# Second attention in groups of four heads: value products of 512 columns, seven buffers of exponentials

## The chip, the cores and the metric

The program runs on one core of a Trainium2 chip. The metric is the device time of one execution in microseconds; the median of three runs of the kernel before is 2198.72 us (2196.76 to 2199.47). Lower is better.

## The reference

Two transformer blocks on 1024 tokens of width 1024, all in float32. The first mixes a windowed attention, a state-space mixer and a gated delta rule, followed by a feed-forward stage. The second block has an attention with 8 query heads and 2 key heads of width 64, and a gated spatial branch beside it. The change concerns only that attention:

```python
def block_attention(q, k, v):                       # 1024 tokens, blocks of 128 queries
    qb = q.reshape(B, S // 128, 128, 2, 4, 64).transpose(1, 0, 3, 4, 2, 5)
    def one_block(q_blk):
        s = jnp.einsum('bhgqd,bhkd->bhgqk', q_blk, kt) * scale
        p = jax.nn.softmax(s, axis=-1)
        return jnp.einsum('bhgqk,bhkd->bhgqd', p, vt)
    o = lax.map(one_block, qb)
```

There is no mask: each of the 8 blocks of queries sees all 1024 keys in each of the 8 heads. That is 64 score tiles of 128 queries by 1024 keys.

## The kernel before, in words

The whole program is one list of items (`schedule`, printed in part below). Each engine walks that list in order and issues what it has to do for each item, with waits on semaphores between the engines; nothing is reordered at run time within ScalarE or VectorE. An item whose work on ScalarE comes early in the list therefore holds up everything that stands behind it on ScalarE.

Float32 products are made with operands split in a high and a low part of a shorter format (`F32R`): the high part is a rounded copy, the low part what is left of the number.

The second attention has these kinds of items:

- `a2s` n: the scores of head tile n. TensorE makes four products of 512 columns (two halves of the keys, high and low part of `kp`), in two of four banks of the `gemm` space, so that two score tiles fit. VectorE then takes the minimum over the 1024 columns (line 2829) into `a2m`.
- `a2e` n: ScalarE makes the exponential of the 1024 scores into a buffer `Pb` and sums it into `a2d` (line 2177); that frees the score banks. There are four `Pb`, and the exponential that reuses one waits for the last turn that reads it.
- `a2x` (m, q): TensorE turns four 128 by 128 blocks of `Pb` (line 1712), two heads of pair m by two blocks of keys, into a bank of the `side` space. ScalarE copies the bank as high part to `PT` (line 2186), and VectorE subtracts that from the bank to make the low part (line 2269, a helper); that frees the bank. There are four pairs of `PT`.
- `a2v` (m, q): the value products of the same quarter, four of 256 columns (line 1724): two blocks of keys by two parts. They add up over q = 0 to 3 in one bank. They wait for the low part. After q = 3 ScalarE copies 256 columns to one of two `ovt` (line 2192).
- `a2o` m: the value tiles hold the high and the low part of the values in 64 columns each, so the result has two halves of 64 rows; two products with `fold` (line 1736) add them up and turn them. VectorE takes the reciprocal of the two sums (line 2838) and scales into `ot` (line 2840).
- `a2t` c: after the four pairs of a block of queries, TensorE turns `ot` (line 1742) and VectorE copies it to `aoT` (line 2844).

The loop runs over 32 pairs. Inside a pair the order is turn, value, turn, exponential, value, scores, turn, value, turn, value, exponential, scores, then the fold; the turns run two quarters ahead of the values, the scores about five head tiles.

The four `side` banks are given out in turn to every product that needs one (the loop over `prod`): a value product of a pair takes the next bank like a turn does.

After the last `a2t` the next stage begins with the products of the unit `vi` (line 1363), and GpSimd and VectorE prepare sums (`c2`) that wait for the last copy to `aoT`.

Of the kernel before, what the change touches and what calls it, by code (L numbers as in the profile page):

```python
# [16 lines left out]
F32R = mybir.dt.float32r  # L17
# [6 lines left out]
P = 128  # L24
# [168 lines left out]
def schedule(units):  # L193
# [86 lines left out]
    pairs = NT * 4  # L280

    def scores(n):
        return [("a2s", n)] if n < 2 * pairs else []

    def exps(n):
        return [("a2e", n)] if n < 2 * pairs else []

    s += [("a2s", 0), ("a2s", 1), ("a2e", 0), ("a2s", 2), ("a2e", 1), ("a2s", 3), ("a2x", (0, 0)), ("a2e", 2),
          ("a2x", (0, 1)), ("a2s", 4), ("a2e", 3)]
    for m in range(pairs):  # L290
        nxt = m + 1 < pairs
        s += [("a2x", (m, 2))] + [("a2v", (m, 0)), ("a2x", (m, 3))] + exps(2 * m + 4) + [("a2v", (m, 1))] + scores(2 * m + 5)
        s += [("a2x", (m + 1, 0))] * nxt + [("a2v", (m, 2))] + [("a2x", (m + 1, 1))] * nxt
        s += [("a2v", (m, 3))] + exps(2 * m + 5) + scores(2 * m + 6)
        s += [("a2t", m // 4 - 1)] * (m % 4 == 0 and m > 0) + [("a2o", m)]
# [48 lines left out]
def build_program(nc, a, out):  # L344
# [7 lines left out]
    prod, n = {}, 0  # L352
    for it in sched:
        for key in products_of(it):
            prod[it, key] = n
            n += 1
# [165 lines left out]
    with ctx:  # L522
# [33 lines left out]
        a2d = sbuf("a2d", [8], 107.5)  # L556
        a2r = sbuf("a2r", [2], 107.625)
# [119 lines left out]
        ovt = [sbuf(f"ovt{i}", [256], 214 + i) for i in range(2)]  # L677
# [160 lines left out]
        def scores_consumed(eng, h):  # L838

            gemm_consumed(eng, ("s", h))  # L840
# [181 lines left out]
        def hslice(c):  # L1022
            return slice(c * P, (c + 1) * P)
# [305 lines left out]
        def _(pe):  # L1329
# [128 lines left out]
            for it in sched:  # L1458
# [246 lines left out]
                elif kind == "a2x":  # L1705
                    m, q = j
                    if q == 0:
                        scores_consumed(pe, 2 * m)
                        scores_consumed(pe, 2 * m + 1)
                    b = bank((it, 0))  # L1710
                    for i in range(4):
                        last = tr(b[:, hslice(i)], Pb[(2 * m + i % 2) % 4][:, hslice(2 * q + i // 2)], ident)
                    done(last, (it, 0))
                elif kind == "a2v":
                    m, q = j
# [3 lines left out]
                    key = ("a2v", (m, 0)), 0  # L1719
# [6 lines left out]
                    if q < 3:  # L1726
                        last.then_inc(N["pt_used"], 1)
                    else:
                        done(last, key)
                elif kind == "a2o":  # L1730
                    side_consumed(pe, (("a2v", (j, 0)), 0))
                    if j == 0:
                        pe.wait_ge(N["fold_ready"], 1)
                    b = bank((it, 0))
                    for i in range(2):
                        last = mm(b[:, hslice(i)], ovt[j % 2][:, hslice(i)], fold[:], start=True, stop=True)
                    done(last, (it, 0))
                elif kind == "a2t":
                    side_consumed(pe, (("a2o", 4 * j + 3), 0))
                    b = bank((it, 0))  # L1740
                    for i in range(4):
                        last = tr(b[:, hslice(i)], ot[:, hslice(i)], ident)
                    done(last, (it, 0))
                elif kind == "sp":
                    if j == 0:
                        pe.wait_ge(N["ln_done"], 1)
                        side_consumed(pe, (("ln", 0), 0))
                        side_consumed(pe, (("ln", 0), 1))
                    b = bank((it, 0))
                    for g in range(8):  # L1750
                        r = 64 * (g % 2)
                        last = mm(b[r:r + 64, hslice(g // 2)], vv[:, j, g * 64:g * 64 + 64], wsT[:, g, :], start=True, stop=True)
                    done(last, (it, 0))

        @block.scalar
        def _(act):
# [161 lines left out]
            for it in sched:  # L1918
# [183 lines left out]
                elif kind == "load":  # L2102
# [32 lines left out]
                    elif j == 3:  # L2135
                        side_consumed(act, (("a2t", NT - 1), 0))
                        side_product(act, (("a2v", (NT * 4 - 1, 0)), 0))
# [34 lines left out]
                elif kind == "a2e":  # L2172
                    act.wait_ge(N["a2_max"], j + 1)
                    if j >= 4:
                        side_product(act, (("a2x", (j // 2 - 2, 3)), 0))
                    g = scores_product(act, j)
                    step.frees_scores(af(Pb[j % 4][:], g[:], ACT.Exp, bias=a2m[:, j % 4:j % 4 + 1], scale=-1.0,
                                         accum_out=a2d[:, j % 8:j % 8 + 1]), j)
                elif kind == "a2x":
                    m, q = j  # L2180
                    if m > 0 and q < 3:
                        act.wait_ge(N["pt_used"], 3 * (m - 1) + q + 1)
                    elif m > 0:
                        side_product(act, (("a2v", (m - 1, 0)), 0))
                    b = side_product(act, (it, 0))
                    step(af(PT[q][0][:], b[:], ACT.Copy), "hi_ready")  # L2186
                elif kind == "a2v" and j[1] == 3:
                    key = ("a2v", (j[0], 0)), 0
                    if j[0] >= 2:
                        side_product(act, (("a2o", j[0] - 2), 0))  # L2190
                    b = side_product(act, key)
                    step.frees(af(ovt[j[0] % 2][:], b[:, 0:256], ACT.Copy), key)
# [47 lines left out]
        def _(dve):  # L2240
# [250 lines left out]
            for it in sched:  # L2491
# [338 lines left out]
                elif kind == "a2x":  # L2830
                    q = j[1]
                    b = side_product(dve, (it, 0))
                    low(PT[q][1][:], b[:], PT[q][0][:], (it, 0))
                elif kind == "a2o":
                    h = 2 * j % 8
                    for i in range(2):
                        scores_consumed(dve, 2 * j + i)
                    step(v.reciprocal(a2r[:], a2d[:, h:h + 2]))
                    b = side_product(dve, (it, 0))
                    step.frees(v.tensor_tensor(h64(ot[:, h * 64:h * 64 + P]), b[:, 0:256].rearrange("p (h n) -> p h n", h=2)[:, :, 0:64],  # L2840
                                               widen(a2r[:], 64), ALU.mult), (it, 0))
# [59 lines left out]
```

## Time and profile before

| | us |
|---|---|
| median of three runs | 2198.72 |
| the profiled execution | 2200.33 |
| its span | 2198.5 |
| TensorE (PE) busy in the span | 2088.7 (95%) |
| VectorE (DVE) | 1293.2 (59%) |
| ScalarE (ACT) | 952.3 (43%) |
| GpSimd (POOL) | 991.4 (45%) |
| the second attention, first scores to first product of the next stage | 1467.57 to 1680.18 |

The span is the time from the first to the last instruction; the run is a little longer. Busy shares over the whole span mix stages with different limits, so the attention has to be read in its own stretch. Durations of matmuls overlap, since they are pipelined: the pace of TensorE is the distance from one start to the next, not the duration. In a list of instructions in order of time, a row gives start, duration, engine, line, operation, what it writes and reads, and the count of merged instructions; brackets give idle time of the engine before it and who ended it.

### The profile page before, as it was taken

The page shows a single profiled execution, that of the slowest core. Times are in us where ns is not written, and L with a number is a line of the kernel's source. Part 1 is how long each engine was busy: PE and PEld are TensorE (multiplying, and loading weights), DVE is VectorE, ACT ScalarE, POOL GpSimd, SP SyncE. Part 2 cuts the span into 40 slices and gives each one's busy share as a digit, 9 for nine tenths or more (in the row PEclk, how much of TensorE's full clock was granted, in tenths as well). Part 3 has the DMA queues.
Part 4 walks back from the last instruction along what each step waited for, and adds up shares of the span by engine and source line. Part 5 has one row for each costly group of instructions (what it writes and reads, how often), then busy time and mean ns, then how long its engine had stood idle before and what let it go on. Part 6 is the DMA issues. An engine that isn't in the chain of part 4 may idle for free. (4 is left out here: it accounts for less than half of the span.)

```text
span 2198.5 us, 29977 instructions
## 1 busy us (share of the span) xinstructions
PE 2088.7 (95%) x10653; PEld 1756.5 (80%) x10661; DVE 1293.2 (59%) x1872; ACT 952.3 (43%) x1691; POOL 991.4 (45%) x723
## 2 busy tenths in 40 slices
PE   6999999889998999999999988989999999999997
PEld 6888887778787788888888867768888888887886
DVE  4443704867447743434379797789997865225532
ACT  4332215556224434343455654248884445444011
POOL 1333424443345688888840312210002569885344
PEclk9999998999999999999999999999999999999999
DMA  4233422363612122222244434210001102333331
GB/s 154 64 114 115 130 67 42 67 133 54 158 58 87 29 58 68 77 68 77 68 158 145 148 86 134 97 30 1 1 1 35 39 24 55 115 96 106 106 125 77
DMA packets 185892, 179.49 MB, mean 82 GB/s; under 512 B 27556, under 2 KB 147088, under 8 KB 184336
## 3 DMA queue, kind: packets, MB, share of 16 engines
q1 hardware_dynamic: 157568, 107.51, 16.9%
q10 hardware_dynamic: 19216, 46.99, 5.8%
q0 software_dynamic: 8960, 23.07, 4.8%
q8 instruction: 86, 1.41, 0.3%
q14 instruction: 62, 0.51, 0.1%
HBM read 150.81 MB, written 49.81 MB: 91 GB/s over the span
## 5 line engine op out<-in xcount | busy, mean ns | idle before, releaser
L1221 POOL TENSOR_SCALAR w_hi<-w_raw 128x1024 fp32r<-128x1024 f32 x67 | 76.3, 1139 | 468.9 <-issue 309.1
L1363 PE MATMUL gemm<-h_hi,w_hi 128*128 128x512 f32 x688 | 272.8, 397 | 4.8 <-POOL h_lo L1275 4.8
L1365 PE MATMUL gemm<-h_hi,w_lo 128*128 128x512 f32 x688 | 269.2, 391 | 0.0
L1364 PE MATMUL gemm<-h_lo,w_hi 128*128 128x512 f32 x688 | 268.8, 391 | 0.0
L969 POOL TENSOR_TENSOR w_lo<-wsum,w_hi 128x512 fp32r<-128x512 f32 x160 | 214.5, 1341 | 100.4 <-ACT w_hi L1837 92.4
L1837 ACT ACTIVATE w_hi<-wsum 128x512 fp32r<-128x512 f32 x171 | 108.2, 633 | 182.5 <-POOL wsum L960 94.2
L969 POOL TENSOR_TENSOR w_lo<-w_raw,w_hi 128x512 fp32r<-128x512 f32 x86 | 117.3, 1364 | 138.4 <-ACT w_hi L1837 133.7
L1224 POOL TENSOR_TENSOR w_lo<-w_raw,w_hi 128x1024 fp32r<-128x1024 f32 x67 | 166.2, 2480 | 5.6
L1445 PE MATMUL gemm<-h_hi,w_hi 128*128 128x512 f32 x416 | 162.0, 389 | 0.0
L1446 PE MATMUL gemm<-h_lo,w_hi 128*128 128x512 f32 x416 | 161.9, 389 | 0.0
L1447 PE MATMUL gemm<-h_hi,w_lo 128*128 128x512 f32 x416 | 161.9, 389 | 0.0
L1363 PEld LDWEIGHTS gemm<-h_hi,w_hi 128*128 128x128 f32 x688 | 130.0, 189 | 33.9 <-issue 8.3
L1365 PEld LDWEIGHTS gemm<-h_hi,w_lo 128*128 128x128 f32 x688 | 129.7, 189 | 27.4
L1364 PEld LDWEIGHTS gemm<-h_lo,w_hi 128*128 128x128 f32 x688 | 130.1, 189 | 25.7
L960 POOL TENSOR_TENSOR wsum<-w_raw,w_raw 128x512 f32<-128x512 f32 x96 | 129.3, 1347 | 7.5
L1270 POOL TENSOR_TENSOR wt<-h_lo 128x512 f32<-128x512 f32 x12 | 18.9, 1575 | 223.8 <-DVE aoT L2847 219.0
L2300 DVE SCALAR_TENSOR_TENSOR cacc<-cin,cols,cacc 128x1024 f32<-128x1024 f32 x42 | 65.5, 1560 | 84.2 <-ACT cacc L1796 83.2
L2366 DVE TENSOR_TENSOR ca<-m,gemm 128x512 f32<-128x512 f32 x32 | 22.0, 688 | 146.8 <-ACT m L1905 146.7
L1837 ACT ACTIVATE w_hi<-w_raw 128x512 fp32r<-128x512 f32 x130 | 82.4, 634 | 47.5 <-PE gemm L1447 36.0
L1445 PE MATMUL gemm<-cmb,w_hi 128*128 128x512 f32 x240 | 94.2, 392 | 2.9 <-POOL w_lo L969 2.9
L2269 DVE TENSOR_TENSOR PT<-side,PT 128x512 fp32r<-128x512 f32 x128 | 88.5, 691 | 12.6 <-ACT PT L2186 5.9
L1447 PE MATMUL gemm<-cmb,w_lo 128*128 128x512 f32 x240 | 94.1, 392 | 0.0
(492 smaller groups left out, 5411.3 us busy)
## 6 DMA issues: line engine op xcount, KB each, us to landing
w_raw<-in_w_in SPq DMA_DIRECT2D x60, 512.0 KB, 4.0
down_sums<-in_ffn_w_down POOLq DMA_DIRECT2D x24, 768.0 KB, 7.1
w_raw<-in_ffn_w_gate SPq DMA_DIRECT2D x22, 512.0 KB, 4.0
w_raw<-in_ffn_w_up SPq DMA_DIRECT2D x22, 512.0 KB, 4.1
w_raw<-down_sums SPq DMA_DIRECT2D x44, 256.0 KB, 2.7
w_raw<-in_ffn_w_down SPq DMA_DIRECT2D x44, 256.0 KB, 2.9
w_raw<-in_w_out SPq DMA_DIRECT2D x16, 512.0 KB, 3.8
sig_spill<-quad ACTq DMA_DIRECT2D x5, 1024.0 KB, 3.8
```

Source lines behind the costliest of these rows:

```text
L960: step(ops.tensor_tensor(wsum[sum_of[n]["buf"]][:], x, y, op), "w_sum" if who == "pool" else "w_sum_v")
L969: ops.tensor_tensor(quarter(wlo, slot), x, quarter(whi, slot), ALU.subtract).then_inc(w_split, 1)
L1221: gp.tensor_scalar(hi[:], raw[key % 4][:], 1.0, 0.0, ALU.mult, ALU.add).then_inc(pool_hi, 1)
L1224: gp.tensor_tensor(lo[:], raw[key % 4][:], hi[:], ALU.subtract).then_inc(w_split, 1)
L1363: mm(o, hi[:, k, m], act[0][:, k, t], start=k == 0, stop=False)
L1364: mm(o, hi[:, k, m], act[1][:, k, t], start=False, stop=False)
L1365: last = mm(o, lo[:, k, m], act[0][:, k, t], start=False, stop=k == kt - 1)
L1445: mm(o, hi[:, k, :], b[0], start=k == 0, stop=False)
L1446: mm(o, hi[:, k, :], b[1], start=False, stop=False)
L1447: last = mm(o, lo[:, k, :], b[0], start=False, stop=k == 3)
L1837: step(af(quarter(whi, slot), x, ACT.Copy), "w_quarter_hi")
L2269: ins = v.tensor_tensor(dst, b, hi, ALU.subtract)
```

## The change

Pairs of heads become groups of four heads, two groups in each block of queries, 16 in all. A turn takes one block of keys for four heads, so a bank holds 512 columns that all meet the same value tile: the value products are two of 512 columns instead of four of 256. The products of a group add up over q = 0 to 7. They have `side` bank 3 to themselves; turns, folds and turns of `ot` rotate over banks 0 to 2. There are seven `Pb`, three pairs of `PT` and one `ovt` of 512 columns. The fold is four products of 64 columns for four heads, reciprocal and scaling serve four heads at once. The order of the items is new: the exponentials of the next group stand at k = 0, 2, 4 and 5 of the eight steps, scores at the odd steps, and before the loop six scores and four exponentials stand ahead of the first turn. Other stages keep their banks.

```diff
-    pairs = NT * 4
+    groups = 2 * NT
...
+    def turned(n):
+        return [("a2x", (n // 8, n % 8))] if n < 8 * groups else []
+
+    s += scores(0) + scores(1)
+    for n in range(4):
+        s += exps(n) + scores(n + 2)
+    s += turned(0) + turned(1)
+    for g in range(groups):
+        ahead = 4 * g + 4
+        for k in range(8):
+            if k % 2 == 0 and k < 6:
+                s += exps(ahead + k // 2)
+            elif k == 5:
+                s += exps(ahead + 3)
+            x, v = turned(8 * g + k + 2), [("a2v", (g, k))]
+            s += v + x if k == 6 else x + v
+            if k % 2:
+                s += scores(ahead + (k + 3) // 2)
+            if k == 1 and g > 0:
+                s += [("a2t", (g - 1) // 2 - 1)] * (g % 2 and g > 1) + [("a2o", g - 1)]
+    s.append(("a2o", groups - 1))
...
+            if it[0] == "a2v":
+                b = 3
+            elif it[0] in ("a2x", "a2o", "a2t"):
+                b, turn = turn % 3, turn + 1
+            else:
+                b, n = n % 4, n + 1
+            prod[it, key] = b + 4 * side_uses[b]
+            side_uses[b] += 1
...
-        Pb = [sbuf(f"Pb{i}", [T], 180 + 4 * i) for i in range(4)]
-        PT = [[sbuf(f"PT{i}_{k}", [512], 196 + 4 * i + 2 * k, F32R) for k in range(2)] for i in range(4)]
+        Pb = [sbuf(f"Pb{i}", [T], x) for i, x in enumerate((180, 184, 188, 192, 208, 97, 101))]
+        PT = [[sbuf(f"PT{i}_{k}", [512], 196 + 4 * i + 2 * k, F32R) for k in range(2)] for i in range(3)]
...
                     for i in range(4):
-                        last = tr(b[:, hslice(i)], Pb[(2 * m + i % 2) % 4][:, hslice(2 * q + i // 2)], ident)
+                        last = tr(b[:, hslice(i)], Pb[(4 * g + i) % 7][:, hslice(q)], ident)
...
-                    for i in range(2):
-                        for part in range(2):
-                            last = mm(b[:, 0:256], vp[:, 2 * q + i, m % 4 // 2, :], PT[q][part][:, 256 * i:256 * i + 256],
-                                      start=q == 0 and i == 0 and part == 0, stop=q == 3 and i == 1 and part == 1)
+                    for part in range(2):
+                        last = mm(b[:], vp[:, q, g % 2, :], PT[(8 * g + q) % 3][part][:], start=q == 0 and part == 0, stop=q == 7 and part == 1)
...
-                    for i in range(2):
-                        last = mm(b[:, hslice(i)], ovt[j % 2][:, hslice(i)], fold[:], start=True, stop=True)
+                    for i in range(4):
+                        last = mm(b[:, 64 * i:64 * i + 64], ovt[:, hslice(i)], fold[:, 0:64], start=True, stop=True)
...
                     act.wait_ge(N["a2_max"], j + 1)
-                    if j >= 4:
-                        side_product(act, (("a2x", (j // 2 - 2, 3)), 0))
+                    if j >= 7:
+                        side_product(act, (("a2x", ((j - 7) // 4, 7)), 0))
...
-                    step.frees(af(ovt[j[0] % 2][:], b[:, 0:256], ACT.Copy), key)
+                    step.frees(af(ovt[:], b[:], ACT.Copy), key)
...
-                    step(v.reciprocal(a2r[:], a2d[:, h:h + 2]))
+                    step(v.reciprocal(a2r[:], a2d[:, h:h + 4]))
```

## Rows read from the trace of the kernel before

**Rows 1.** Busy time by stretch: length, busy (instructions), clock, DMA share, GB/s.
```profile
1482.00:1677.00 195.00, 190.95 (x1391) 171.54 (x1389) 178.51 (x255) 159.18 (x277) 0.00 (x0) 1.00 0.00 1
```
**Rows 2.** TensorE in order of time: fold, turn, value, turn, scores, turn.
```profile
1567.87 0.68 PE L1736 MATMUL side<-fold,ovt 128*128 128x128 f32 x4
1568.38 0.60 PE L1712 MATMUL side<-con,Pb 128*128 128x128 f32 x4
1568.74 0.72 PE L1724 MATMUL side<-PT,vp 128*128 128x256 f32 x4
1569.30 0.60 PE L1712 MATMUL side<-con,Pb 128*128 128x128 f32 x4
...
1570.21 1.08 PE L1703 MATMUL gemm<-kp,qp 128*128 128x512 f32 x4
1571.13 0.60 PE L1712 MATMUL side<-con,Pb 128*128 128x128 f32 x4
```
**Rows 3.** VectorE in order of time: two copies to aoT, one block apart.
```profile
1512.13 0.69 DVE L2844 COPY aoT<-side 128x512 f32<-128x512 f32 x1
...
1537.30 0.69 DVE L2844 COPY aoT<-side 128x512 f32<-128x512 f32 x1
```
**Rows 4.** VectorE in order of time: minimum, copy, reciprocal, scaling, low.
```profile
1561.19 1.22 DVE L2829 TENSOR_REDUCE a2m<-gemm 128x1 f32<-128x1024 f32 x1
1562.45 0.69 DVE L2844 COPY aoT<-side 128x512 f32<-128x512 f32 x1
1563.18 0.17 DVE L2838 RECIPROCAL a2r<-a2d 128x2 f32<-128x2 f32 x1
1563.38 0.29 DVE L2840 TENSOR_TENSOR ot<-side,a2r 128x128 f32<-128x128 f32 x1
1563.70 0.69 DVE L2269 TENSOR_TENSOR PT<-side,PT 128x512 fp32r<-128x512 f32 x1
```
**Rows 5.** ScalarE in order of time: exponential, then the next copy to PT.
```profile
1564.60 1.11 ACT L2177 ACTIVATE Pb<-gemm,a2m 128x1024 f32<-128x1024 f32 x1
...
1565.84 0.60 ACT L2186 ACTIVATE PT<-side 128x512 fp32r<-128x512 f32 x1
```
**Rows 6.** All engines in order of time, end of the attention, where waits show latencies.
```profile
1670.88 0.60 PE L1712 MATMUL side<-con,Pb 128*128 128x128 f32 x4
...
1671.59 0.60 ACT L2186 ACTIVATE PT<-side 128x512 fp32r<-128x512 f32 x1 [0.32 <-PE side L1712]
...
1672.32 0.69 DVE L2269 TENSOR_TENSOR PT<-side,PT 128x512 fp32r<-128x512 f32 x1 [0.23 <-ACT PT L2186]
...
1676.57 0.69 DVE L2269 TENSOR_TENSOR PT<-side,PT 128x512 fp32r<-128x512 f32 x1 [0.21 <-ACT PT L2186]
...
1677.31 0.74 PE L1724 MATMUL side<-PT,vp 128*128 128x256 f32 x4 [0.16 <-DVE PT L2269]
1678.17 0.38 ACT L2192 ACTIVATE ovt<-side 128x256 f32<-128x256 f32 x1 [1.73 <-PE side L1724]
1678.61 0.71 PE L1736 MATMUL side<-fold,ovt 128*128 128x128 f32 x4 [0.56 <-ACT ovt L2192]
1679.42 0.29 DVE L2840 TENSOR_TENSOR ot<-side,a2r 128x128 f32<-128x128 f32 x1 [1.97 <-PE side L1736]
1679.77 0.66 PE L1742 MATMUL side<-con,ot 128*128 128x128 f32 x4 [0.46 <-DVE ot L2840]
1680.18 0.47 PE L1363 MATMUL gemm<-h_hi,w_hi 128*128 128x512 f32 x1
```
**Rows 7.** All engines in order of time, start of the attention.
```profile
1469.72 1.23 DVE L2829 TENSOR_REDUCE a2m<-gemm 128x1 f32<-128x1024 f32 x1 [2.40 <-PE gemm L1703]
1471.01 1.28 ACT L2177 ACT_TABLE_LOAD   x1 [6.08 <-DVE a2m L2829]
...
1473.56 3.74 PE L1703 MATMUL gemm<-kp,qp 128*128 128x512 f32 x8 [2.24 <-ACT Pb L2177]
...
1477.41 1.23 DVE L2829 TENSOR_REDUCE a2m<-gemm 128x1 f32<-128x1024 f32 x1 [0.44 <-PE gemm L1703]
```

More of the change, by code:

```diff
@@ L277, in schedule @@
     flush()
-    pairs = NT * 4
+    groups = 2 * NT
     def scores(n):
-        return [("a2s", n)] if n < 2 * pairs else []
+        return [("a2s", n)] if n < 4 * groups else []
     def exps(n):
[L286 to L295, printed above, removed]
+        return [("a2e", n)] if n < 4 * groups else []
+    def turned(n):
[18 more added lines that the diff above has]
+    s.append(("a2o", groups - 1))
     s += [("a2t", NT - 1), ("load", 3)]
@@ L352, in build_program @@
     prod, n = {}, 0
+    side_uses, turn = [0] * 4, 0
     for it in sched:
         for key in products_of(it):
-            prod[it, key] = n
-            n += 1
+            if it[0] == "a2v":
[6 more added lines that the diff above has]
+            side_uses[b] += 1
     gemm_use, bank_last, bank_count, at_bank = {}, {}, [0] * 4, 0
@@ L555, in build_program @@
         a2m = sbuf("a2m", [4], 107.4375)
-        a2d = sbuf("a2d", [8], 107.5)
-        a2r = sbuf("a2r", [2], 107.625)
+        a2d = sbuf("a2d", [12], 107.5)
+        a2r = sbuf("a2r", [4], 107.625)
         rs_res = sbuf("rs_res", [NT], 107.65625)
@@ L673, in build_program @@
         qkg = sbuf("qkg", [2, 64], 216.5)
-        Pb = [sbuf(f"Pb{i}", [T], 180 + 4 * i) for i in range(4)]
-        PT = [[sbuf(f"PT{i}_{k}", [512], 196 + 4 * i + 2 * k, F32R) for k in range(2)] for i in range(4)]
+        Pb = [sbuf(f"Pb{i}", [T], x) for i, x in enumerate((180, 184, 188, 192, 208, 97, 101))]
+        PT = [[sbuf(f"PT{i}_{k}", [512], 196 + 4 * i + 2 * k, F32R) for k in range(2)] for i in range(3)]
         ot = sbuf("ot", [512], 212)
-        ovt = [sbuf(f"ovt{i}", [256], 214 + i) for i in range(2)]
+        ovt = sbuf("ovt", [512], 214)
         cmb2 = [[sbuf(f"cmbs{q}_{i}", [4, 512], 124 + 16 * q + 8 * i, F32R) for i in range(2)] for q in range(3)]
@@ L1705, in _ @@
                 elif kind == "a2x":
-                    m, q = j
+                    g, q = j
                     if q == 0:
-                        scores_consumed(pe, 2 * m)
-                        scores_consumed(pe, 2 * m + 1)
+                        for n in range(4):
+                            scores_consumed(pe, 4 * g + n)
                     b = bank((it, 0))
                     for i in range(4):
-                        last = tr(b[:, hslice(i)], Pb[(2 * m + i % 2) % 4][:, hslice(2 * q + i // 2)], ident)
+                        last = tr(b[:, hslice(i)], Pb[(4 * g + i) % 7][:, hslice(q)], ident)
                     done(last, (it, 0))
                 elif kind == "a2v":
-                    m, q = j
+                    g, q = j
                     if j == (0, 0):
@@ L2136, in _ @@
                         side_consumed(act, (("a2t", NT - 1), 0))
-                        side_product(act, (("a2v", (NT * 4 - 1, 0)), 0))
+                        side_product(act, (("a2v", (2 * NT - 1, 0)), 0))
                         act.dma_start(wsr[:], a["w_spatial_2"].rearrange("g i j -> i g j")).then_inc(ln_loaded, 16)
@@ L2830, in _ @@
                 elif kind == "a2x":
-                    q = j[1]
+                    q = (8 * j[0] + j[1]) % 3
                     b = side_product(dve, (it, 0))
@@ L2834, in _ @@
                 elif kind == "a2o":
-                    h = 2 * j % 8
-                    for i in range(2):
-                        scores_consumed(dve, 2 * j + i)
-                    step(v.reciprocal(a2r[:], a2d[:, h:h + 2]))
+                    h = 4 * j % 12
+                    for i in range(4):
+                        scores_consumed(dve, 4 * j + i)
+                    step(v.reciprocal(a2r[:], a2d[:, h:h + 4]))
                     b = side_product(dve, (it, 0))
-                    step.frees(v.tensor_tensor(h64(ot[:, h * 64:h * 64 + P]), b[:, 0:256].rearrange("p (h n) -> p h n", h=2)[:, :, 0:64],
-                                               widen(a2r[:], 64), ALU.mult), (it, 0))
+                    step.frees(v.tensor_tensor(h64(ot[:, 256 * (j % 2):256 * (j % 2) + 256]), h64(b[:, 0:256]), widen(a2r[:], 64), ALU.mult), (it, 0))
                 elif kind == "a2t":
```

30 lines of the change are left out of this document (16 added, 14 removed).

## The prediction

> **What bounds the kernel now.** The change touches only the second attention, so I read that stretch. First the busy times by stretch [rows 1]: in the 195 us from 1482 to 1677 TensorE is busy 190.95 us, VectorE 178.51 and ScalarE 159.18. The reader is to see two engines near full, so the time of one pair of heads has to be rebuilt on each. Second, TensorE's instructions in order of time [rows 2]: X (four transposes) takes 0.36 us to the next start, V (four value products of 256 columns) 0.56, S (four score products of 512 columns) 0.92, the fold 0.51. A pair has 4 X, 4 V, 2 S and a fold: 4 x 0.36 + 4 x 0.56 + 2 x 0.92 + 0.51 = 6.03 us. Third, VectorE in order of time [rows 4], start to start: the minimum over 1024 columns 1.26, the reciprocal 0.20, the scaling of `ot` 0.32, and an instruction of 0.69 us (the copy to `aoT`, and each subtraction, "low", from here) 0.73. A pair has 4 lows, 2 minima, reciprocal and scaling: 2.92 + 2.52 + 0.52 = 5.96 us. Fourth, the length of a block of four pairs between two copies to `aoT` [rows 3]: 1537.30 - 1512.13 = 25.17 us, or 12.59 for two pairs. So TensorE sets the pace at 6.03 with VectorE 0.07 us behind it, and the turn of `ot` once per block costs the rest: 25.17 - 4 x 6.03 = 1.05 us.
>
> **What the change does to each engine's sum.** For a group of four heads (two pairs of before).
>
> TensorE: 8 X stay, 2.88. The 8 V become two products of 512 columns each; S shows what these take, 0.92 / 4 = 0.23, so V is 0.46 instead of 0.56 [rows 2]; 3.68. The 4 S stay, 3.68. The two folds become one of 8 matmul records with half the columns. No row shows a 64-column fold: if the loads of weights set its pace it stays at 2 x 0.51 = 1.02, if the columns do it is 0.51; I take 1.02, the nearer row, and it will turn out to lie off the path. Sum 11.26, against 12.06 before. One saving of 0.10 per V, 128 times, is 12.8 us, if TensorE went on setting the time.
>
> By the Trainium skill ("VectorE: DVE Perf Modes", the errata section's cycle table) a matmul takes max(60, 6 + columns) cycles of 2.4 GHz, an estimate of 0.109 us at 256 columns and 0.216 at 512, so V would go from 0.44 to 0.43 and widening would save next to nothing; the sum of a group would stay near 12.0. The trace has 0.14 per product at 256 columns, so the measurement decides and the saving is real on TensorE; the rule would only cut the faster rival below, to about 2198.
>
> VectorE: 8 lows 5.84, 4 minima 5.04, one reciprocal 0.20, one scaling of 256 columns. For that one I add 128 columns at (0.69 - 0.29) / 384 us each to 0.32, which is 0.45 [rows 4]. Sum 11.53, against 11.92.
>
> ScalarE: one exponential and the reading of its sum take 1.24 to the next start [rows 5], a copy of 512 columns 0.63: 4 x 1.24 + 9 x 0.63 = 10.6. Not a bound by itself.
>
> **The order of the work.** By the sums the stage would go to VectorE's 11.53. But VectorE and ScalarE take their instructions in the order of the schedule, and the new order holds a chain. Call the steps of a group k = 0 to 7; in each a turn X, its copy on ScalarE (hi) and its low on VectorE belong together. The score of the group's last new head is made at k = 3 and its minimum R stands on VectorE behind the low of k = 3. Its exponential E stands at k = 5, on ScalarE **ahead of the hi of k = 5**; it needs R, and by its buffer also the X of k = 5. On VectorE there lies between R and the low of k = 5 only the low of k = 4. So VectorE, after starting R, can start the low of k = 5 only 1.22 (R) + 0.06 (VectorE to ScalarE, [rows 7]: 1469.72 + 1.23 to 1471.01) + 1.24 (E until hi starts, [rows 5]) + 0.73 (hi start to low start, [rows 6]: 1671.59 to 1672.32) = 3.25 us later, and has 1.26 + 0.73 = 1.99 us of work in that time. It stands still for 1.26 us in every group. In the order of before the exponential in mid-pair stands behind both hi of its half, and the other behind two hi and the copy to `ovt`, with two lows on VectorE after its minimum, so no such stall is there.
>
> The period of a group on VectorE is then 3.25 + 7 lows x 0.73 + 3 minima x 1.26 + 0.20 + 0.45 = 12.79 us, against 12.59 before.
>
> Does anything else stand in that ring? I set R of k = 3 at 0 and follow a group with the latencies of [rows 6]: X start to hi start 0.71, low start to V start 0.74, V to `ovt` 0.74 (0.86 less what two products end earlier), `ovt` to fold 0.66. E runs 1.28 to 2.52; the low of k = 4 at 1.26 lets its V start at 2.00; the next X needs all four exponentials, 2.54; V of k = 7 waits for the low of k = 5 until 3.99, and its S ends at 5.38. X, 5.38; V of k = 0 needs the low begun at 5.24, so 5.98, and bank 3 back from `ovt` (4.73 + 0.66 = 5.39); then X, V, S to 8.2, the fold to 9.2, X, V, X, V, S from 10.84 to 11.76, and the next R is due on VectorE at 12.79, its score having begun 1.9 us earlier. The hi's come 0.5 to 0.7 us before VectorE wants them, with three `PT` too, since V of three turns back always stands before an X on TensorE. So TensorE and ScalarE have room, and the ring of 12.79 decides. TensorE's saving is all spent waiting.
>
> The turn of `ot` comes in every second group: on TensorE 0.46 more, and with three banks the X after next needs the bank that VectorE's copy to `aoT` gives back. By the same walk that X starts at 11.42 in place of 10.0, its low at 12.87, and R 0.83 us later than without. Before, it cost 1.05. Bounds 0.73 (the copy alone) and 1.05.
>
> **Start.** The first two scores and exponentials stay (E0 at 1472.29, when the table load of [rows 7] ends, E1 at 1473.54 by the 1.24). New is that all four exponentials and six scores stand ahead of the first X. S2 and S3 keep their place, 1473.56 to 1477.3 at the lower clock [rows 7]; E2 follows its minimum at 1477.03, E3 the minimum of 1477.41 at 1478.70; S4 at 1478.28, S5 at 1479.95 (E3 + 1.25); X0 at 1480.88, hi 1481.60, the low at 1482.39 behind the minimum of S5, the first V at 1483.14. E4 follows the second hi, 2.86 to 4.10 past 1480, so the third low comes at 1484.82, the fourth at 1485.55, the minimum of S6 at 1486.28, lows at 1487.54 and 1488.27, and the R of group 0 at 1489.0.
>
> **The sum.** Groups 1 to 14 each bring an R: 14 x 12.79 = 179.1, and the turn falls in six of them (3, 5, to 13): 6 x 0.83 = 5.0. The R of group 14 starts at 1489.0 + 184.1 = 1673.1. From there no scores are left and it is latency: the low of k = 5 at 3.25, V of k = 7 at 4.0, X at 4.46, V at 5.40, then X, V, the last but one turn, fold, X, V to 8.5 and four more rounds, X at 10.76, its hi 11.48, low 12.21, the last V 12.96, `ovt` 13.70, fold 14.36, scaling 15.64 (0.81 as in [rows 6] and 4 more records), turn 16.12, next stage 16.5. So the next stage begins at 1689.6. Before it begins at 1680.18 [rows 6]. The difference is 9.4 us, and what follows hangs on it one for one: full matmuls, their weights loaded long before.
>
> The profiled execution took 2200.33 us with a span of 2198.5; plus 9.4 it is 2209.7 with a span of 2207.9. It lies 1.6 above the median of the runs, 2198.72; on that the forecast is 2208.1.
>
> Uncertain: the period by 0.1 either way (rounded rows), 1.4 us over 14; the turn 0.7 below to 1.3 above; the start 1.5 either way; the width of the scaling, 0.32 to 0.64 if it doubles, 1.8 below and 2.7 above. Together 2204 to 2212.
>
> **Rivals.**
> First, the stall is covered and the change is faster. For it: each engine's sum falls, TensorE's by 0.8 and VectorE's by 0.4 in a group. Place: between R and the low of k = 5 on VectorE. Its price is the 1.26 us: without it the period is 11.53, 14 x 1.26 = 17.6 less, 2190.5. It decides from the point where more than 9.4 / 14 = 0.67 of the 1.26 us were covered, for instance if R started so early that VectorE had idle time elsewhere. Against: R cannot start before the low of k = 3 has been taken, and the chain behind it is fixed by instructions whose times vary by a few ns. Chance 0.07.
>
> Second, no difference that can be told: 0.2%, 4.4 us, is about what a measurement of this kernel can tell from no change. It needs half the stall and a start or end 1 us better; a score that comes late at VectorE today would also hide some of it. 2200 to 2203. Chance 0.08.
>
> Third, the clock of TensorE falls. It now waits some 1.5 us in a group, at three places (before V of k = 6, of k = 7, of k = 0), where it waited hardly at all. Around the start, 1473.56, eight score products took 3.74 us instead of 2 x 0.92 [rows 2, 7], the lower level, after idle stretches over 2 us. Single waits here are under 1 us, and the end of the stage before has such waits with V still at 0.74 us for its four [rows 6]; so I think little of it. One stretch of 10 us at 1.2 GHz does half its work, so up to 5 us: 2213. Chance 0.06.
>
> **How the numbers follow.** The forecast has 0.79: 2208.1, 2204 to 2212. Faster by over 0.2%: the first rival, 0.07. Within 0.2%: the second and a little of the forecast's low end, 0.09. Slower: 0.84. The range reaches to 2202 and 2213 to take in part of the second and third.
>
> **What would show it.** After: V two records at 0.23; VectorE idle some 1.3 us before the low of k = 5, released by ScalarE, about 15 times; blocks of two groups of 26.4 us between copies to `aoT` instead of 25.17; TensorE's busy share down in the stretch, with waits on low before V; the next stage beginning near 1690. The forecast is wrong if VectorE has no such idle time, if the exponential at k = 5 does not end just before the hi there, or if the clock shows half level inside the stage.

## The result and the profile after

The changed kernel takes 2211.51 us (median of four runs, 2210.23 to 2212.75) against 2197.74 us for the kernel before (four runs, 2196.04 to 2199.47): a ratio of 1.0062, 95% interval 1.0049 to 1.0074. It is slower by 13.8 us. The forecast was 2208.1 us, in a range of 2202 to 2213.

The profiled execution took 2211.57 us with a span of 2209.7, 11.2 more than before. The attention, from the first scores to the next stage, took 223.81 us (1464.68 to 1688.50) against 212.61, which is 11.2 more as well. Outside it two differences cancel in these two executions. What lies ahead runs the same program in both kernels and is 2.9 us shorter here; it varies from one execution to the next (the attention begins between 1463.5 and 1468.6 in the profiled executions of all runs). What follows is 2.9 us longer, and 1.3 of it stand in every profiled execution with groups of four, as shown below. The medians differ by 2.5 us more than the spans because the profiled execution of before lay 2.6 above its own median.

The lines of the file have moved: X is now line 1732, V 1743, S 1723, the fold 1754, the turn of `ot` 1760, E 2195, hi 2206, low 2289, R 2849.

First the busy times by stretch, as in [rows 1] (length, busy and count of TensorE, its weight loads, VectorE, ScalarE, GpSimd, then the granted clock, DMA share, GB/s): the attention behind its start, two short stretches in the start, and the first 3.5 us of the next stage.

```profile
1480.00:1672.00 192.00, 185.23 (x1075) 148.16 (x1075) 164.35 (x211) 150.01 (x251) 0.00 (x0) 1.00 0.00 1
1477.00:1479.00 2.00, 2.00 (x7) 1.51 (x7) 1.13 (x2) 0.00 (x0) 0.00 (x0) 0.50 0.00 0
1479.00:1481.00 2.00, 1.90 (x11) 1.66 (x9) 1.65 (x2) 1.09 (x2) 0.00 (x0) 0.65 0.00 0
...
1688.00:1690.00 2.00, 1.92 (x8) 1.63 (x9) 1.14 (x3) 0.00 (x0) 0.00 (x0) 0.65 0.00 0
1690.00:1692.00 2.00, 2.00 (x7) 1.52 (x6) 1.93 (x3) 0.00 (x0) 1.02 (x1) 0.50 0.46 131
```

The last two stretches hold 1.6 of the 2.9 us behind the attention. The granted clock is at the lower level at the start of the next stage, where before it was 1.00: the eleventh product of that stage starts 3.97 us after the first one, 2.38 before. Six of the eleven profiled executions with groups of four show this, neither of the two with pairs does. The other 1.3 us are one product 138 us later, which waits for VectorE 1.45 us, where it waited 0.18 before (at 1815.48):

```profile
1826.67 0.47 PE L1465 MATMUL gemm<-cmbs,w_hi 128*128 128x512 f32 x1 [1.45 <-DVE quad L2386]
```

All eleven executions with groups of four have 1.44 to 1.47 us there. Why VectorE comes later at that place is not shown.

VectorE is busy 86% of the attention, where it was busy 92% before; TensorE's share fell from 98% to 96%, which says little, since the durations of its products overlap. So VectorE, which had few gaps before, now has more. Where, the waits tell (engine and line, waited for; us in total, times, longest), from 1495 to 1670:

```profile
ACT PT L2206 <- PE side L1732: 28.2, 40, 1.3
DVE PT L2289 <- ACT PT L2206: 18.3, 19, 1.3
```

The first line looks largest and means little: ScalarE is not the bound, and it waited 24.2 us for turns in the same window before. The second is new: VectorE's lows wait 18.3 us for hi, where they waited 2.2. Thirteen of the nineteen are one place that comes once in every group, with 1.32 to 1.34 us each. All engines in order of time show it:

```profile
1565.77 1.23 DVE L2849 TENSOR_REDUCE a2m<-gemm 128x1 f32<-128x1024 f32 x1
1567.03 0.69 DVE L2289 TENSOR_TENSOR PT<-side,PT 128x512 fp32r<-128x512 f32 x1
1567.08 1.12 ACT L2195 ACTIVATE Pb<-gemm,a2m 128x1024 f32<-128x1024 f32 x1 [0.70 <-DVE a2m L2849]
1568.31 0.60 ACT L2206 ACTIVATE PT<-side 128x512 fp32r<-128x512 f32 x1
1569.04 0.69 DVE L2289 TENSOR_TENSOR PT<-side,PT 128x512 fp32r<-128x512 f32 x1 [1.32 <-ACT PT L2206]
```

Read it downwards. R of k = 3 ends and releases E, which had waited 0.70 us for it; the hi of k = 5 stands behind E on ScalarE; VectorE has one low to do meanwhile, and then 1.32 us of nothing. From R to the held low it takes 3.27 us.

TensorE in order of time, with the rows that answer to [rows 2]:

```profile
1561.44 1.00 PE L1754 MATMUL side<-fold,ovt 128*128 128x64 f32 x8
1562.28 0.61 PE L1732 MATMUL side<-con,Pb 128*128 128x128 f32 x4
1562.64 0.71 PE L1743 MATMUL side<-PT,vp 128*128 128x512 f32 x2
1563.19 0.60 PE L1732 MATMUL side<-con,Pb 128*128 128x128 f32 x4
1563.55 0.70 PE L1743 MATMUL side<-PT,vp 128*128 128x512 f32 x2
1564.08 1.09 PE L1723 MATMUL gemm<-kp,qp 128*128 128x512 f32 x4
1565.01 0.60 PE L1732 MATMUL side<-con,Pb 128*128 128x128 f32 x4
```

X takes 0.36 to the next start, S 0.93, the fold 0.84. **V takes 0.53 to 0.55**, hardly less than the 0.56 of before. By these a group asks TensorE for 8 x 0.36 + 8 x 0.55 + 4 x 0.92 + 0.84 = 11.80 us, where the prediction had 11.26 and the kernel before 12.06.

Two copies to `aoT`, one block of two groups apart, as in [rows 3]:

```profile
1549.98 0.69 DVE L2863 COPY aoT<-side 128x512 f32<-128x512 f32 x1
...
1576.44 0.69 DVE L2863 COPY aoT<-side 128x512 f32<-128x512 f32 x1
```

26.46 us, against 25.17 before.

### The profile page after: what moved, and what is told of

Same layout as the page of the kernel before. It is cut to its first block and busy times, and to the rows that moved or that the text cites. A ratio compares the mean times of both kernels' runs of the same rounds, so it can differ in the third digit from the quotient of the medians.

```text
span 2209.7 us, 29350 instructions
## 1 busy us (share of the span) xinstructions
PE 2088.8 (95%) x10397; PEld 1736.2 (79%) x10405; DVE 1288.9 (58%) x1840; ACT 949.5 (43%) x1675; POOL 990.3 (45%) x723
## 5 line engine op out<-in xcount | busy, mean ns | idle before, releaser
L1743 PE MATMUL side<-PT,vp 128*128 128x512 f32 x256 | 90.6, 435 | 4.6 <-DVE PT L2289 4.2
```

The lines of the kernel that those rows point to most:

```text
L1743: last = mm(b[:], vp[:, q, g % 2, :], PT[(8 * g + q) % 3][part][:], start=q == 0 and part == 0, stop=q == 7 and part == 1)
```

## The experiments

Times are medians; ratios are to the kernel before, run beside each on the same chip, with a 95% interval. "Group" is the mean distance from the low of k = 5 in one group to that of the next, over ten groups, the turn of `ot` included; the changed kernel has 13.23 there, and an attention of 223.8 us. All but one of them change the changed kernel.

| edit | us | ratio | group, us | attention, us |
|---|---|---|---|---|
| exponential of k = 5 behind the turn there | 2206.43 | 1.0037 [1.0022, 1.0051] | 13.02 | 220.3 |
| score one step earlier | 2213.54 | 1.0072 [1.0057, 1.0087] | 13.26 | 224.0 |
| exponential one step earlier | 2235.55 | 1.0171 [1.0156, 1.0186] | 14.75 | 247.5 |
| turn of `ot` in the hole | 2207.72 | 1.0043 [1.0030, 1.0056] | 12.82 | 217.4 |
| every fourth exponential short | 2203.13 | 1.0030 [1.0018, 1.0042] | 12.72 | 215.4 |
| extra products on TensorE | 2214.82 | 1.0078 [1.0060, 1.0097] | 13.49 | 228.4 |
| narrow products | 2210.47 | 1.0060 [1.0044, 1.0075] | 13.24 | 222.6 |
| kernel before, exponential ahead of a turn | 2221.11 | 1.0104 [1.0087, 1.0121] | 14.18 (two pairs) | 235.9 |
| all parts, other order | 2193.41 | 0.9976 [0.9967, 0.9986] | 12.05 | 205.7 |
| the same with extra products | 2206.60 | 1.0044 [1.0030, 1.0058] | 12.94 | 219.4 |
| the same with narrow products | 2196.61 | 0.9985 [0.9976, 0.9994] | 12.13 | 207.0 |

### Is it the exponential ahead of the hi?

**A shorter exponential.** If R, E, hi, low is the ring that sets the group's time, taking half a microsecond out of E takes half a microsecond out of the group, though ScalarE is far from full.

```diff
+                    if j % 4 == 3 and j >= 7:
+                        step.frees_scores(af(Pb[j % 7][:, 0:512], g[:, 0:512], ACT.Copy, accum_out=a2d[:, j % 12:j % 12 + 1]), j)
+                    else:
```

> The exponential at k = 5 (each fourth head, from the second group on) is replaced by a copy of half its columns, some 0.5 us shorter by the rows of the copies to PT; the attention's result is no longer that of the reference. All else is in place. The chain from the minimum of k = 3 to the low of k = 5 goes from 3.25 to 2.74 us, the hole before that low from 1.3 to 0.8, 14 x 0.5 = 7 us less, 2204.5. If the three PT, the one ovt or the banks held the group up, ScalarE's shorter time would bring under 2 us.

2203.13 us. ScalarE by line (count, busy us, mean ns, idle before) shows the edit, 599 ns in place of 1115:

```profile
L2198 ACT ACTIVATE Pb<-gemm,a2m 128x1024 f32<-128x1024 f32 x44 | 49.1, 1115 | 1.4
L2196 ACT ACTIVATE Pb<-gemm 128x512 f32<-128x512 f32 x15 | 9.0, 599 | 7.9 <-DVE a2m L2852 7.9
```

VectorE in order of time shows its effect, the held low of one group:

```profile
1563.00 0.69 DVE L2292 TENSOR_TENSOR PT<-side,PT 128x512 fp32r<-128x512 f32 x1 [0.81 <-ACT PT L2209]
```

E is 0.52 us shorter, the hole 1.32 - 0.81 = 0.51 and the group 0.51. So the ring sets the time of the group: what is taken out of it comes off one for one.

**The same fault put into the kernel before.** The mid-pair exponential goes ahead of the pair's last turn, and nothing else changes.

```diff
-        s += [("a2x", (m, 2))] + [("a2v", (m, 0)), ("a2x", (m, 3))] + exps(2 * m + 4) + [("a2v", (m, 1))] + scores(2 * m + 5)
+        s += [("a2x", (m, 2))] + [("a2v", (m, 0))] + exps(2 * m + 4) + [("a2x", (m, 3)), ("a2v", (m, 1))] + scores(2 * m + 5)
```

> The kernel before, with one item of each pair moved: the exponential in mid-pair stands ahead of the pair's last turn instead of behind it, so ahead of that turn's hi on ScalarE; its buffer makes it wait for that turn on TensorE. No other part of the change is in it. If the order of exponential and hi is the cause, it costs here too: the hi comes 1.24 us later, and VectorE, which ran without a gap there, stands still for about 1.2 us ahead of that low once in each pair; 31 pairs, 30 to 38 us more, 2227 to 2236. If the loss came from the new buffers, banks or the wide products, this kernel stays at 2197 or loses a few us.

2221.11 us: slower, two pairs take 14.18 us in place of 12.58, but by less than expected. VectorE and ScalarE in order of time, two of the places:

```profile
1567.06 1.12 ACT L2177 ACTIVATE Pb<-gemm,a2m 128x1024 f32<-128x1024 f32 x1 [0.75 <-DVE a2m L2829]
1567.21 0.29 DVE L2840 TENSOR_TENSOR ot<-side,a2r 128x128 f32<-128x128 f32 x1
1567.53 0.69 DVE L2269 TENSOR_TENSOR PT<-side,PT 128x512 fp32r<-128x512 f32 x1
...
1569.02 0.69 DVE L2269 TENSOR_TENSOR PT<-side,PT 128x512 fp32r<-128x512 f32 x1 [0.80 <-ACT PT L2186]
...
1575.29 1.11 ACT L2177 ACTIVATE Pb<-gemm,a2m 128x1024 f32<-128x1024 f32 x1 [1.81 <-PE side L1712]
...
1577.26 0.69 DVE L2269 TENSOR_TENSOR PT<-side,PT 128x512 fp32r<-128x512 f32 x1 [1.60 <-ACT PT L2186]
```

The hole of the changed kernel opens in a kernel that has none of the other parts of the change. It is 0.80 here, as reciprocal and scaling lie beside the wait as well (0.20 + 0.32 of the 1.32), and 1.60 where E also waits for a turn. What VectorE happens to have behind R is part of the price. The Trainium skill ("Perfetto Trace Analysis", the section on the TensorE instruction) states that ScalarE and VectorE are strictly first in, first out. The rows agree: the low at 1569.02 waits for a hi that started behind E (1567.06 + 1.24 = 1568.30, and 0.73 from hi to low).

**Work put into the hole.** The turn of `ot`, with its copy of 0.69 us, moves to k = 4 of the even groups.

```diff
-                s += [("a2t", (g - 1) // 2 - 1)] * (g % 2 and g > 1) + [("a2o", g - 1)]
+                s += [("a2o", g - 1)]
+            if k == 4 and g > 0 and g % 2 == 0:
+                s += [("a2t", g // 2 - 1)]
```

> Only the turn of ot is moved, from k = 1 of the odd groups to k = 4 of the even group before, so that VectorE's copy to aoT (0.73 us) comes between the low of k = 4 and the low of k = 5, where VectorE stands still 1.3 us in the changed kernel. If that hole is real idle time on the path, the copy costs nothing there: the groups with a turn fall from 13.66 to 12.8, seven times 0.86 is 6.0 us less, 2205.5. If the hole only mirrors a wait elsewhere, the copy costs its 0.73 there too: 2211.5.

2207.72 us. VectorE in order of time:

```profile
1566.53 0.69 DVE L2865 COPY aoT<-side 128x512 f32<-128x512 f32 x1
1567.86 0.69 DVE L2291 TENSOR_TENSOR PT<-side,PT 128x512 fp32r<-128x512 f32 x1 [0.64 <-ACT PT L2208]
```

The hole shrinks from 1.32 to 0.64 where the copy lies in it; every group now takes 12.8 us, where it was 12.8 and 13.66 in turn. The copy became free: the attention is 6.4 us shorter, and the ratio falls from 1.0062 to 1.0043. The time is 2.2 us above the expected 2205.5; in the profiled execution what lies outside the attention takes 2.3 us more than in that of the changed kernel.

### Does moving the exponential mend it?

**One step earlier**, ahead of the hi of k = 4, directly behind its minimum.

```diff
-            elif k == 5:
+            if k == 4:
                 s += exps(ahead + 3)
```

> The other direction: the same exponential at k = 4, ahead of the hi of k = 4. Theory A: nothing but the minimum itself lies in the chain, now to the low of k = 4; the stall grows by one low to 1.99 us, period 13.52, 14 x 0.73 = 10.2 us more, 2221.7. Theory B: no more than 2 us from 2211.5.

2235.55 us. VectorE and ScalarE in order of time:

```profile
1563.36 1.11 ACT L2195 ACTIVATE Pb<-gemm,a2m 128x1024 f32<-128x1024 f32 x1 [0.94 <-DVE a2m L2849]
...
1565.32 1.42 DVE L2289 TENSOR_TENSOR PT<-side,PT 128x512 fp32r<-128x512 f32 x2 [2.06 <-ACT PT L2206]
```

With no low between R and the held one the hole is 2.06 us, 0.74 more than 1.32, the one low fewer (0.73). The group grew by 1.52, twice that: VectorE now waits elsewhere too, ahead of minima and lows of the next steps, and the granted clock is 0.96 from 1500 to 1660, where it was 1.00. The expectation, 2221.7, missed: it counted the hole alone, and the wait went on into the next steps.

**One step later**, behind the turn of k = 5.

```diff
-            elif k == 5:
-                s += exps(ahead + 3)
             x, v = turned(8 * g + k + 2), [("a2v", (g, k))]
+            if k == 5:
+                x = x + exps(ahead + 3)
```

> One exponential moved: the one at k = 5 stands behind the hi of k = 5 on ScalarE instead of ahead of it. Theory A (the order makes VectorE stand still 1.26 us between the minimum of k = 3 and the low of k = 5): that stall goes; by the same walk a new one of about 0.4 us comes before the low of k = 0, where ScalarE makes the copy to ovt, an exponential and a hi in a row. Period of a group 11.94 instead of 12.79, 14 times: 11.9 us less, 2199.6. Theory B (three PT, one ovt and three banks hold the turns up, wherever the exponential stands): within 2 us of 2211.5.

2206.43 us, between the two. The hole ahead of the low of k = 5 is gone (0.03 to 0.06 us, where two instructions in a row have 0.03), but all engines in order of time show a new one behind it:

```profile
1557.15 1.06 PE L1732 MATMUL side<-con,Pb 128*128 128x128 f32 x8 [0.37 <-ACT Pb L2195]
...
1558.62 1.42 DVE L2289 TENSOR_TENSOR PT<-side,PT 128x512 fp32r<-128x512 f32 x2 [0.89 <-ACT PT L2206]
```

The first turn of a group needs the exponentials of all four heads. E, now 0.6 us later, holds that turn up, and so its hi and low. Both theories missed: the hole was real, but 1.3 us of hole were not 1.3 us to be had.

**The score one step earlier**, so that R, and E with it, come sooner.

```diff
-            if k % 2:
-                s += scores(ahead + (k + 3) // 2)
+            if k in (1, 2, 5, 7):
+                s += scores(ahead + 3 if k == 2 else ahead + (k + 3) // 2)
```

> The score of the last new head of a group at k = 2 instead of k = 3, so that its minimum stands one low earlier on VectorE. Theory A: two lows, not one, lie in the 3.25 us from minimum to the low of k = 5; the stall is 0.53 instead of 1.26, period 12.06, 14 x 0.73 = 10.2 us less, 2201.3. Theory B: no more than 2 us from 2211.5.

2213.54 us, no gain. ScalarE and VectorE in order of time:

```profile
1566.84 1.12 ACT L2195 ACTIVATE Pb<-gemm,a2m 128x1024 f32<-128x1024 f32 x1
1568.07 0.60 ACT L2206 ACTIVATE PT<-side 128x512 fp32r<-128x512 f32 x1
1568.70 1.11 ACT L2195 ACTIVATE Pb<-gemm,a2m 128x1024 f32<-128x1024 f32 x1
1569.94 0.60 ACT L2206 ACTIVATE PT<-side 128x512 fp32r<-128x512 f32 x1
1570.67 0.69 DVE L2289 TENSOR_TENSOR PT<-side,PT 128x512 fp32r<-128x512 f32 x1 [1.18 <-ACT PT L2206]
```

E no longer waits for R; instead exponential, hi, E, hi stand back to back on ScalarE, 3.7 us from 1566.84 to 1570.54, and the held low waits 1.18 us for the end of this chain. With exponentials at k = 4 and at k = 5 ScalarE itself is late there, whoever releases them. So it takes another spacing of the exponentials, with turns ahead of them.

**All parts of the change, in another order.** Per group, with X and V numbered by their quarter (X8 and X9 are the next group's first turns), E and S by the head, counted from the next group's first, O the fold of the group before and T the turn of `ot` in every second group. Before the loop the first two turns stand ahead of the sixth score.

```diff
+        for x in "T E0 X2 V0 X3 V1 E1 S2 X4 X5 V2 V3 S3 E2 X6 V4 X7 V5 O S4 E3 V6 X8 X9 V7 S5".split():
+            s += make[x[0]](int(x[1:] or 0))
```

> All parts of the change stay (512 columns, seven buffers, fold of 64 columns, bank 3), only the order of the items is another: the exponentials stand behind the hi of their step (after k = 1, 3 and 6, and one at the start), the score of k = 5 and the fold come between the turn of k = 5 and the first turn of the next group, which waits for the fourth exponential, and the turn of ot at the start of the odd groups; two turns ahead of the sixth score at the start. If order alone is at fault, VectorE's sum of 11.53 a group comes into reach: with 0.73 per block for the copy and 0.1 to 0.5 of waits left, 12.0 to 12.4 a group against 13.23, 14 x 0.8 to 1.2 and 1 us at the start: 2194 to 2199. If the parts themselves are at fault it stays over 2205.

2193.41 us, 18 us under the changed kernel and 0.24% under the kernel before. VectorE's waits for hi, from 1495 to 1660:

```profile
DVE PT L2281 <- ACT PT L2198: 3.5, 9, 1.0
```

3.5 us are left of the 18.3. The parts are the same, so the order was at fault.

### What were the wider products worth?

**Extra products in the changed kernel**: the product of the low part is made twice in every second step, 0.92 us per group.

```diff
+                    parts = (0, 1) if q % 2 else (0, 1, 1)
+                    for n, part in enumerate(parts):
```

> The changed kernel with more work on TensorE alone: in every second step the product with the low part is made twice (so a small term counts double), 4 more products of 512 columns in a group, 0.92 us, 14.7 us in all. TensorE's sum of a group goes from 11.26 to 12.18. If the order of the work on ScalarE and VectorE sets the 12.8 us of a group, TensorE has this time to spare: within 2 us of 2211.5. If TensorE still set the time: 2226.

2214.82 us, 3.3 more, where no more than 2 were expected: the group grows by 0.26, so about 0.66 of the 0.92 lay in waits. The rest is paid because TensorE's turn at k = 5 comes late and holds E up; from R to the held low it now takes 3.52 us, 0.25 more:

```profile
ACT Pb L2196 <- PE side L1732: 6.3, 12, 0.5
```

**The same extra products in the reordered version.**

> The reordered version, with the product of the low part made twice in every second step: 4 products of 512 columns more per group (0.92 us by the pace of 0.23), about what the wide value products and the fold saved per group (12.06 - 11.08 = 0.98 by starts in order of time). Question: is the saving on TensorE of any use once the order no longer stalls VectorE? Theory A (both engines near their sums: VectorE 11.53 + 0.36 for the turn = 11.9 of a measured 12.05, TensorE 11.08 + 0.23 = 11.3 before and 12.2 with the extra): TensorE becomes the bound, the group goes from 12.05 to 12.2-12.5, 2.5 to 7 us over 15 groups, so 2196 to 2200.5, about the kernel before. Rival: VectorE alone bounds and TensorE has a slack of 0.9, so less than 1.5 us are lost: 2193-2195. Second rival: every product is on the path: 14.7 us, 2208.

2206.60 us: the group went from 12.05 to 12.94, 0.89 of 0.92. The favoured theory missed; nearly all is paid. TensorE therefore has next to no slack in the reordered version (its own waits there add up to 0.5 us from 1495 to 1660), and its 11.26 cannot be right. The rows of V and the next pair of runs say where it fails.

**Narrow products again**: two of 256 columns in place of one of 512, in both orders (the first product of each group stays wide).

```diff
-                        last = mm(b[:], vp[:, q, g % 2, :], PT[(8 * g + q) % 3][part][:], start=q == 0 and part == 0, stop=q == 7 and part == 1)
+                        for t in [slice(0, 512)] if q == part == 0 else [slice(0, 256), slice(256, 512)]:
+                            last = mm(b[:, t], vp[:, q, g % 2, :], PT[(8 * g + q) % 3][part][:, t], start=q == 0 and part == 0, stop=q == 7 and part == 1 and t.stop == 512)
```

> The reordered version with its value products narrow again: two products of 256 columns, each with its own weight load, in place of each one of 512 (but for the first of each group, which opens the bank). Question: what does the widening save on TensorE, in a version where TensorE was seen to set the pace (an extra 0.92 us of products per group cost 0.89)? Theory A (the step of the prediction: V 0.56 against 0.46, 0.10 per V): 0.8 us per group come back, period 12.05 -> 12.8, time near 2205. Theory B (a V in the changed kernel takes 0.55 from its start to the next one's, against 0.56 before, because the 0.56 held a gap of 0.08 at the change from turns to values and not only the four products): about 0.01 to 0.03 per V, period 12.1-12.3, time 2194-2197.

> The changed kernel with its value products narrow in the same way. By the prediction's step 0.8 us per group are added to a TensorE that waits; the doubled products (0.92 per group) cost 0.3 per group here, so some 0.25 per group would be paid: 2214-2215. If a narrow V takes only 0.01 to 0.03 more, nothing that can be told: 2210.5-2212.5.

2196.61 and 2210.47 us. In the reordered order the group takes 12.13 in place of 12.05: widening is worth 0.08 us per group, not 0.8. In the changed kernel nothing can be told. TensorE in order of time tells why; first the reordered version with wide products, then with narrow ones:

```profile
1560.10 1.18 PE L1715 MATMUL gemm<-kp,qp 128*128 128x512 f32 x4
1561.11 0.62 PE L1735 MATMUL side<-PT,vp 128*128 128x512 f32 x2
1561.57 1.04 PE L1724 MATMUL side<-con,Pb 128*128 128x128 f32 x8
1562.36 0.70 PE L1735 MATMUL side<-PT,vp 128*128 128x512 f32 x2
1562.90 1.09 PE L1715 MATMUL gemm<-kp,qp 128*128 128x512 f32 x4
...
1567.89 1.17 PE L1735 MATMUL side<-PT,vp 128*128 128x512 f32 x4
1568.91 1.08 PE L1715 MATMUL gemm<-kp,qp 128*128 128x512 f32 x4
```

```profile
1560.06 1.20 PE L1736 MATMUL side<-PT,vp 128*128 128x256 f32 x8
1561.09 1.09 PE L1715 MATMUL gemm<-kp,qp 128*128 128x512 f32 x4
...
1562.38 0.72 PE L1736 MATMUL side<-PT,vp 128*128 128x256 f32 x4
1562.93 0.60 PE L1724 MATMUL side<-con,Pb 128*128 128x128 f32 x4
```

One V behind a turn takes 0.54 wide and 0.55 narrow; two V in a row take 1.02 and 1.03. So the second V costs 0.48 in both: 0.24 per wide product, 0.12 per narrow one. A product's time follows its columns. What the first V takes more is no price of the change of operation, for the turn ahead of it takes as much less: two turns take 0.79 (at 1561.57), and with 0.36 for the one ahead of the V the other takes 0.43. In the same way the V at 1561.11, behind scores, takes 0.46, and the scores ahead of it 1.01 in place of 0.93. A start moves with what stands ahead, the sum does not. The 0.56 of before held some 0.08 that belong to the turn ahead, at any width of the products.

## Why the prediction was right, and which steps of it were not

**The ring: right.** "VectorE stands still for 1.26 us in every group": 1.32. From R to the held low, 3.25 predicted, 3.27 measured. The period, 12.79 predicted, is 12.79 to 12.81 in groups without the turn of `ot`; the turn of `ot`, 0.83, is 0.84 to 0.87 where it falls; the block of two groups, "26.4", is 26.46. From the R of group 0 to that of group 14 the prediction had 184.1 us and the trace has 184.33. That the ring is a cause and no mere neighbour is shown by the short exponential (0.52 us out of E, 0.51 out of the group) and by the kernel before, where the same order alone opens the same hole.

**TensorE's sum: wrong.** "V is 0.46 instead of 0.56", and with it "12.8 us in all" and the sum of 11.26. The step divided 0.56, a start-to-start time behind a turn, by four products and took S's pace, a time in a row of equal products, for the new ones. In such a row the new V does take 0.46 to 0.48, but the old one takes 0.48 there and a turn 0.43. Behind a turn, as the other terms were read, V is 0.53 to 0.55 and the sum 11.80. The Trainium skill ("VectorE: DVE Perf Modes", the errata section's cycle table) gives 0.44 for four products of 256 columns and 0.43 for two of 512, so that widening saves next to nothing; the prediction set this aside for its row. These are estimates from its figures. The runs agree with the page within 0.01 on the difference (0.01 per V), and not on the level: 0.46 to 0.48 for a V that stands behind no turn. "TensorE's saving is all spent waiting" is then half true: the waits are there, but the saving was 12.06 - 11.80 = 0.26 per group, 0.18 of it the fold (0.84, where 1.02 was taken). The time came out because V stands outside the ring that decides.

**"By the sums the stage would go to VectorE's 11.53": wrong for the same reason.** With the stall gone TensorE is next, at 11.80 and half a turn of `ot` (0.44): 12.02. The reordered version has 12.05 (mostly 11.8 in groups without the turn of `ot` and 12.23 with it), and with 0.92 us of products more 12.94. So the first rival's 2190.5 was priced on the wrong engine; a kernel without the stall reaches 2193.4. The rival itself fell, as forecast: VectorE had no idle time elsewhere to cover the hole.

**Start and tail: a little short.** From the first scores to the R of group 0 the prediction had 1489.0 - 1467.57 = 21.43 and the trace has 22.59. The rows that answer to [rows 7]:

```profile
1475.42 1.19 PE L1723 MATMUL gemm<-kp,qp 128*128 128x512 f32 x4 [1.31 <-ACT Pb L2195]
...
1476.78 1.93 PE L1723 MATMUL gemm<-kp,qp 128*128 128x512 f32 x4 [0.17 <-ACT Pb L2195]
1478.50 2.40 PE L1732 MATMUL side<-con,Pb 128*128 128x128 f32 x12
...
1487.27 1.22 DVE L2849 TENSOR_REDUCE a2m<-gemm 128x1 f32<-128x1024 f32 x1
```

TensorE waits in the start for exponentials, 1.31 us ahead of S4, and in the stretches 1477 to 1481 its granted clock is 0.50 and 0.65, mostly the lower level: S5 takes 1.72 to the next start in place of 0.92. The prediction knew that level from [rows 7], but carried it only over S2 and S3. This is the term of its sum that missed by most inside the attention. The tail took 16.90 (R at 1671.60, next stage at 1688.50) for 16.5.

**The remainder.** The forecast was 3.4 us low. In the attention it had 9.4 us and the trace has 11.2: 1.2 from the start, 0.4 from the tail, 0.2 from the ring. The other 1.6 lies outside. "What follows hangs on it one for one" was wrong: what follows is 2.9 us longer, 1.6 of it at the lower clock and 1.3 at one late product. In the profiled executions this is hidden by the shorter stretch ahead. The prediction had taken 1.6 off because before's profiled run lay above its median; that this was sound and the 2.9 us behind the attention outweighed it fits the numbers, but is not shown by the medians. So the forecast put two terms at nothing, the lower clock behind S3 and any change behind the attention; both go the same way, and together they still leave the time inside the range.

**The third rival**, the clock, did not touch the groups (1.00 over the whole stretch from 1480 to 1672), but it touched the start and the first 3.5 us of the next stage. With the exponential one step earlier, whose gaps are 2 us, it is 0.96 from 1500 to 1660.

Where the reordered version's gain over the kernel before comes from is worked out and not tested part by part: per block 25.17 - 2 x 12.05 = 1.07 us, of which the fold explains 0.36 (two groups of 1.02 - 0.84) and the wide products 0.16 (two of 0.08, this one measured); the rest, 0.55, is near what the turn of `ot` gave back, 1.05 us of the block before and 0.44 now.

## What to carry to other kernels

When engines take their work in the order of a list, find for each instruction with a long wait what stands behind it on its engine and who waits for that; add up the ring, and compare it with the engines' sums before believing a saving in one of them. An instruction that waits for another engine belongs behind the work that is ready, with enough on the other engine to fill its latency, and moving it by one place moves the hole more often than it closes it: it took a new order of the whole group. A duration read from one start to the next belongs to the pair of operations, so read the price of one more of a kind from rows that differ in their count alone, and never mix the two kinds of price in one sum. Look past the end of the stage that was changed, too: here 2.9 us lay behind it.

## What the runs showed of the hardware

- Value products in a row cost by their columns, 0.12 us for 256 and 0.23 to 0.24 for 512. The first V behind a turn takes 0.06 to 0.08 more to the next start, whatever its width, and the turn ahead of it as much less (0.36 in place of 0.43).
- Eight fold products of 64 columns take 0.84 us, 0.105 each; four of 128 columns took 0.51, 0.13 each [rows 2]. Half the columns saved a fifth.
- In the start TensorE's granted clock fell to 0.50 behind a wait of 1.31 us and 1.36 us of scores, and was 1.00 again from 1481. In the groups TensorE's single waits were 0.62 us at most, and the clock stayed at 1.00; with the exponential one step earlier they reached 1.95 us, and it was 0.96.
